# Half gathers of expert rows on every second partition, and twelve gathers in two parts

**Trace summary.** One profiled execution on the slowest core, in us unless ns is written; L12 is line 12 of the kernel. 1 busy time (PEld: TensorE's weight loads), 2 busy tenths in 40 slices (PEclk: granted clock), 3 DMA queues, 4 the chain that ended last, 5 costly groups with the idle time before them and its releaser, 6 DMA issues. The chain is left out here.

```text
span 2014.5 us, 23919 instructions; the slowest of 8 cores (1987.7 to 2014.5 us)
## 1 busy us (share of the span) xinstructions
PE 1760.8 (87%) x9345; PEld 1272.0 (63%) x9345; DVE 1133.8 (56%) x2079; ACT 696.5 (35%) x1141; POOL 108.5 (5%) x132
## 2 busy tenths in 40 slices
PE   6999999999999999999999899999979955544444
PEld 5877777787777877777778687777745431121111
DVE  5565476586877676466577576863143510074333
ACT  4333445354344442444545334542132110011101
POOL 0000000000000000000000000001000010014321
PEclk7999999999999999999999888899978976665555
DMA  5874367767886794457677975425899999989997
GB/s 191 293 263 168 125 237 247 260 229 256 289 294 259 245 342 171 158 177 256 225 251 240 305 274 218 185 87 173 302 336 340 342 337 344 340 231 292 344 333 286
DMA packets 74816, 515.87 MB, mean 256 GB/s; under 512 B 8688, under 2 KB 9088, under 8 KB 14544
## 3 DMA queue, kind: packets, MB, share of 16 engines
q1 hardware_dynamic: 59696, 422.44, 59.5%
q0 software_dynamic: 15008, 91.91, 14.5%
HBM read 511.95 MB, written 2.36 MB: 255 GB/s over the span
## 5 line engine op out<-in xcount | busy, mean ns | idle before, releaser
L2216 DVE TENSOR_TENSOR pool_r<-pool,pool_r 128x1024 fp32r<-128x1024 f32 x352 | 414.7, 1220 | 160.0 <-ACT pool_r L1744 157.1
L1744 ACT CAST pool_r<-pool 128x1024 fp32r<-128x1024 f32 x352 | 351.4, 1051 | 298.0 <-DMA pool<-in_stream_dram 287.2
L307 PE MATMUL ps<-pool_r,h_r 128*128 128x512 f32 x1056 | 437.3, 414 | 9.2 <-DVE pool_r L2216 7.8
L308 PE MATMUL ps<-pool_r,h_r 128*128 128x512 f32 x1056 | 419.5, 397 | 0.0
L309 PE MATMUL ps<-pool_r,act_r 128*128 128x512 f32 x1024 | 405.8, 396 | 0.0
L307 PEld LDWEIGHTS ps<-pool_r,h_r 128*128 128x128 f32 x1056 | 203.4, 193 | 85.3 <-issue 39.7
L308 PEld LDWEIGHTS ps<-pool_r,h_r 128*128 128x128 f32 x1056 | 203.6, 193 | 40.0 <-issue 1.5
L309 PEld LDWEIGHTS ps<-pool_r,act_r 128*128 128x128 f32 x1024 | 196.1, 192 | 42.8
L364 DVE SCALAR_TENSOR_TENSOR wsmall<-pool,cols,wsmall 128x512 f32<-128x512 f32 x240 | 180.2, 751 | 31.0 <-DMA pool<-in_stream_dram 24.2
L1404 PE MATMUL ps<-pool,z 128*32 128x512 f32 x800 | 128.4, 749 | 57.6 <-DMA pool<-in_stream_dram 54.0
L309 PE MATMUL ps<-pool_r,z_r 128*128 128x512 f32 x352 | 141.1, 401 | 0.0
(11 more groups left out here) (498 smaller groups left out, 2335.8 us busy)
## 6 DMA issues: line engine op xcount, KB each, us to landing
pool<-in_stream_dram SPq DMA_DIRECT2D x400, 1024.0 KB, 7.5
r<-in_w_ple_dram POOLq DMA_DIRECT2D x8, 512.0 KB, 8.8
act<-in_w_uq_dram POOLq DMA_DIRECT2D x6, 576.0 KB, 11.1
act<-in_w_ukv_dram POOLq DMA_DIRECT2D x4, 768.0 KB, 10.9
act<-in_x_dram SPq DMA_DIRECT2D x4, 512.0 KB, 11.4
act<-in_x_dram POOLq DMA_DIRECT2D x4, 512.0 KB, 8.2
first_layer<-act POOLq DMA_DIRECT2D x1, 2048.0 KB, 15.0
act<-first_layer POOLq DMA_DIRECT2D x4, 512.0 KB, 10.2
```

The costliest lines, as they stand in the source:

```text
L307: pe.matmul(out, lhs[0], rhs[0], start=start, stop=False)
L308: pe.matmul(out, lhs[0], rhs[1], start=False, stop=False)
L1744: sc.copy(pool_r[:, RAW + w % HIGH, :], pool_f[:, i % RAW, :]).then_inc(half_high, 1)
L2216: dve.tensor_tensor(pool_r[:, i % RAW, :], pool_f[:, i % RAW, :], pool_r[:, RAW + w % HIGH, :], ALU.subtract).then_inc(half_low, 1)
```

**Old kernel.**

- runs, us: 2122.82, 2003.74, 1999.96; median 2003.74
- profiled execution: 2016.33 us; span of its slowest core (core 5) 2014.5 us
- spans of the cores: 1987.7 to 2014.5 us
- busy share of the span on core 5: PE 87%, DVE 56%, ACT 35%, GpSimd 5%
- read from memory on core 5: 511.95 MB, 255 GB/s over the span
- queue of GpSimd's DMAs (q0, the gathers among them): 91.91 MB of 515.87 MB
- VectorE at L3052 waits for down rows: 113.5 us, mostly for a DMA
- TensorE at L1719 waits for up rows: 92.8 us, 76.7 us of it for a DMA

**Reference program.**

```
sv, si = top_k(s, 16)                       # 128 sub-keys, two halves, 8 heads
cand_s = sv[:, :, 0, :, None] + sv[:, :, 1, None, :]
best_s, best_j = top_k(cand_s, 16)
eid = take_along_axis(cand_i, best_j)       # (token, head, 16)
g = softmax(best_s)
act = gelu(einsum('thkd,td->thk', expert_down[eid], tb))
out = einsum('thk,thkd->td', g * act, expert_up[eid])
```

**Change tried.** The first twelve gathers come in two parts, not eight: there are four more buffers, in `h` and `r2`. The first part of a gather writes its 64 rows to the even partitions, the second part to the odd ones (`[half:P:2]`). Since experts and gate weights stand in the order of two blocks of 64, two matmuls with a permuted identity (`to_rows`) put them into the interleaved order after the second choice: `expert_all` for the whole gathers, `selT[:, 1]` for the gate weights. GpSimd waits for `placed` ahead of the first whole gather. The odd buffers of the stream now count on semaphores of the ring (`raw_full`, with `full_before`) in place of their own.

```diff
+        GBUFS = BUFS + 4
+        to_rows = act[:, 5120:5120 + P]
+
+        def gather_buf(i):
+
+            i %= GBUFS
+            return buf(i) if i < BUFS else (h, r2)[(i - BUFS) // 2][:, (i - BUFS) % 2 * PIECE:][:, 0:PIECE]
...
-        own_full = [sem(f"high_full{i // 2}") if i % 2 else piece_full[i // 2] for i in range(BUFS)]
+        own_full = [raw_full[i // 2] if i % 2 else piece_full[i // 2] for i in range(BUFS)]
...
+                    pool.tensor_copy(to_rows.rearrange("p (i h) -> p i h", h=2), ident[:, :].rearrange("p (h i) -> p i h", h=2)).then_inc(tables_made, 1)
...
-                    def gather(g, rows, of=expert):
+                    def gather(g, dst, offsets):
                         kind, tok = GATHERS[g]
-                        pool.indirect_dma_start(out=buf(g % BUFS)[rows], out_offset=None, in_=t["down" if kind == "down" else "up"],
-                                                in_offset=bass.IndirectOffsetOnAxis(ap=of[0:rows.stop - rows.start, tok:tok + 1], axis=0)).then_inc(gathered[g % BUFS], 16)
+                        pool.indirect_dma_start(out=dst, out_offset=None, in_=t["down" if kind == "down" else "up"],
+                                                in_offset=bass.IndirectOffsetOnAxis(ap=offsets[:, tok:tok + 1], axis=0)).then_inc(gathered[g % GBUFS], 16)
                     for half in range(2):
                         pool.wait_ge(experts_ready, half + 1)
-                        for g in range(BUFS):
+                        for g in range(GBUFS):
                             if half == 0:
-                                pool.wait_ge(own_used[g], loads_before(g) + own_loads(g))
-                            gather(g, slice(half * P // 2, (half + 1) * P // 2), (expert, expert_late)[half])
-                    for g in range(BUFS, len(GATHERS)):
-                        kind0, tok0 = GATHERS[g - BUFS]
+                                if g < BUFS:
+                                    pool.wait_ge(own_used[g], loads_before(g) + own_loads(g))
+                                elif g == BUFS:
+                                    pool.wait_ge(gate_full, 2)
+                            gather(g, gather_buf(g)[half:P:2], (expert, expert_late)[half][0:P // 2])
+                    pool.wait_ge(placed, 1)
+                    for g in range(GBUFS, len(GATHERS)):
+                        kind0, tok0 = GATHERS[g - GBUFS]
                         if kind0 == "down":
                             pool.wait_ge(dots_made, 2 * tok0 + 2)
                         else:
                             pool.wait_ge(up_done, tok0 + 1)
-                        gather(g, slice(0, P))
+                        gather(g, gather_buf(g), expert_all)
...
+                    def place():
+
+                        pe.wait_ge(chosen, 1)
+                        pe.matmul(ps[:, 7, OWN:2 * OWN], to_rows, selT[:, 0, :], start=True, stop=True)
+                        pe.matmul(ps[:, 7, 2 * OWN:3 * OWN], to_rows, selT[:, 2, :], start=True, stop=True).then_inc(placed_full, 1)
                     for tok in range(OWN + LAG):
                         if tok < OWN:
                             repeat_row(tok)
+                        if tok == 0:
+                            place()
...
-                        sc.activation(hid_cols[:, tok, tok:tok + 1], hidden[:, tok:tok + 1], ACT.Copy, scale=selT[:, 2, tok:tok + 1]).then_inc(hid_made, 1)
+                        sc.activation(hid_cols[:, tok, tok:tok + 1], hidden[:, tok:tok + 1], ACT.Copy, scale=selT[:, 1, tok:tok + 1]).then_inc(hid_made, 1)
...
                     choose(1)
+                    dve.drain().then_inc(chosen, 1)
+                    dve.wait_ge(placed_full, 1)
+                    dve.tensor_copy(expert_all, ps[:, 7, OWN:2 * OWN]).then_inc(placed, 1)
+                    chain(dve, "dve", dve.tensor_copy(selT[:, 1, :], ps[:, 7, 2 * OWN:3 * OWN]))
```

More of the change, by code:

```diff
@@ L180 @@
 RING, W_AT, A_AT, RING_DONE, RING_SPLIT = layer_order()
+RAW_LOADS = [sum(i % 2 == 0 and i % RAW // 2 == r for i in range(len(RING))) for r in range(RAW // 2)]
 W_HALF = [W_AT[l, q, half][0] for l in range(DEPTH) for q in range(SLOTS) for half in range(2)]
@@ L676, in build_program @@
         expert_late = z[:, 8928:8960].bitcast(U32)
+        expert_all = z[:, 8960:8992].bitcast(U32)
         dots = z[:, 8832:8896].rearrange("p (n e) -> p n e", e=2)
@@ L703, in loads_before, with full_before @@
             return 0 if i % 2 else (3 if i < PIECES else 1)
+        def full_before(i):
+            return RAW_LOADS[i // 2] if i % 2 else loads_before(i)
         def own_loads(i):
@@ L834, in build_program @@
         experts_ready = sem("experts_ready")
+        chosen, placed_full, placed = sem("chosen"), sem("placed_full"), sem("placed")
         tables_made = sem("tables_made")
@@ L840, in build_program @@
         result = sem("result")
-        gathered = [sem(f"gathered{i}") for i in range(BUFS)]
-        own_full = [sem(f"high_full{i // 2}") if i % 2 else piece_full[i // 2] for i in range(BUFS)]
+        gathered = [sem(f"gathered{i}") for i in range(GBUFS)]
+        own_full = [raw_full[i // 2] if i % 2 else piece_full[i // 2] for i in range(BUFS)]
         own_used = [sem(f"high_used{i // 2}") if i % 2 else piece_used[i // 2] for i in range(BUFS)]
@@ L1400, in in_piece @@
                         i, n_ = piece(c, j)
-                        pe.wait_ge(own_full[i], 16 * (loads_before(i) + n_ + 1))
+                        pe.wait_ge(own_full[i], 16 * (full_before(i) + n_ + 1))
                         for q in range(PIECE_KT):
@@ L1695, in _ @@
                     score_keys(1)
-                    pe.wait_ge(tables_made, 2)
+                    pe.wait_ge(tables_made, 3)
                     pe.wait_ge(x2_scaled, 2)
@@ L1716, in weigh_up @@
                         pe.wait_ge(hid_made, tok + 1)
-                        pe.wait_ge(gathered[i % BUFS], 16 * (i // BUFS + 2))
+                        pe.wait_ge(gathered[i % GBUFS], 16 * (i // GBUFS + 2))
                         for g in range(GROUPS):
-                            mm = pe.matmul(ps[32 * g:32 * g + 32, 6, :], hid_cols[:, tok, :], buf(i)[:, g * CHUNK:(g + 1) * CHUNK],
+                            mm = pe.matmul(ps[32 * g:32 * g + 32, 6, :], hid_cols[:, tok, :], gather_buf(i)[:, g * CHUNK:(g + 1) * CHUNK],
                                            start=(tok == 0), stop=(tok == OWN - 1), tile_position=(0, 32 * g))
                         mm.then_inc(up_done, 1)
+                    def place():
+                        pe.wait_ge(chosen, 1)
+                        pe.matmul(ps[:, 7, OWN:2 * OWN], to_rows, selT[:, 0, :], start=True, stop=True)
+                        pe.matmul(ps[:, 7, 2 * OWN:3 * OWN], to_rows, selT[:, 2, :], start=True, stop=True).then_inc(placed_full, 1)
                     for tok in range(OWN + LAG):
@@ L3042, in _ @@
                     choose(1)
+                    dve.drain().then_inc(chosen, 1)
+                    dve.wait_ge(placed_full, 1)
+                    dve.tensor_copy(expert_all, ps[:, 7, OWN:2 * OWN]).then_inc(placed, 1)
+                    chain(dve, "dve", dve.tensor_copy(selT[:, 1, :], ps[:, 7, 2 * OWN:3 * OWN]))
                     for tok in range(OWN):
                         i = GATHER_AT["down", tok]
-                        dve.wait_ge(gathered[i % BUFS], 16 * (i // BUFS + 2))
+                        dve.wait_ge(gathered[i % GBUFS], 16 * (i // GBUFS + 2))
                         for e in range(2):
@@ L3051, in _ @@
                                 dve.wait_ge(dots_made, u - 1)
-                            dve.tensor_tensor_reduce(junk[u % 2], buf(i)[:, e * 1024:(e + 1) * 1024], ps[:, 2 * (u % 3):2 * (u % 3) + 2, :].rearrange("p b n -> p (b n)"),
+                            dve.tensor_tensor_reduce(junk[u % 2], gather_buf(i)[:, e * 1024:(e + 1) * 1024], ps[:, 2 * (u % 3):2 * (u % 3) + 2, :].rearrange("p b n -> p (b n)"),
                                                      1.0, 0.0, ALU.mult, ALU.add, dots[:, tok, e:e + 1]).then_inc(dots_made, 1)
```

**After the run.** Run time went down by 0.6%.

| | before | changed |
|---|---|---|
| median, us | 2006.02 | 1995.8 |
| fast runs against fast runs | 1 | 0.994, 95% interval 0.9915 to 0.9964 |
| span of the slowest core in the profile, us | 2014.5 (core 5) | 1995.1 (core 0) |
| first gather issued on that core, us | 1790.26 | 1780.65 |

The medians are of twelve executions of each kernel. In two of the twelve of the changed kernel (2117.82 and 2176.78 us) the cores of one die show a granted clock of 0.777 to 0.86 where the others show 0.90 to 0.91; the ratio is of the executions without such a slowdown.

The account below looks back on a forecast made before the run. Bound: memory traffic of the expert stage. Twelve halves to 1810.6 us, then 60.8 MB from 1812.8 to 1993.3, 12 us before 2005.45; forecast 1991 us, 8 in 10 between 1980 and 2005.

Parts of the forecast that it names:

- The memory traffic sets the end: Expert stage: the chain of waits closes with gathers landing at 2005.45 us; about 9 us of untouched work follow.
- Spreading the rows lifts the rate of half gathers to that of whole ones: Half gathers: 204 to 207 GB/s on 64 neighbouring partitions should become 337 GB/s on every second partition.
- the forecast's sum: Gathers: 6.29 MB take 18.7 us, to 1810.6; the other 60.8 MB start at 1812.8, take 180.5 us, to 1993.3.
- Door 1: The DMA port swizzle: Writes of gathers: partitions 0 to 63 reach only 8 of 16 DMA ports; every second partition would reach all.
- GpSimd issues half gathers faster than their data come: Gather issue: GpSimd needs 1.17 us a gather against 1.55 us of data for a half, so it keeps ahead.
- Twelve half gathers before the second choice are needed: First parts: twelve halves last to 1810.6 us, late experts come at 1811.05; eight would run dry near 1804.
- An idle stretch of 2.2 us before the second parts' data: Between first and second parts: first data end at 1810.6 us, the other data start at 1812.8.
- The placing: After the second choice: two small matmuls and two copies, some 3 us, pass while twelve second halves are queued.
- The forecast's way to slower: Half gathers: low rate belongs to 64-row gathers as such; 24 at 207 GB/s end 9 us later, 2012 us; chance 0.12.
- the second half of the experts as given: Second choice of experts: the late experts were taken to be there at 1811.05 us, with data starting near 1792.

**Why the prediction was right, and what it missed.**

The forecast was 1991 us, 12 us off the end of the stage; measured were 1995.8 us and a gain of about 12 us (7 to 17). Of the 4.8 us between the two times 2.3 lie in the kernel before, whose median was 2003.74 us over the three executions known then and 2006.02 us over twelve.

Some words for what follows: a half gather brings 64 of the 128 rows of a gather, its first part after the first choice of experts and its second part after the second choice. The late issue is that of the first of the second parts. Times of the stage are means of the eight cores of one profile.

The main cause, shown: half gathers that write 64 neighbouring partitions move 204 to 212 GB/s with the DMA engines fully busy; the same gathers on every second partition move 358 GB/s (first parts) and 300 GB/s (second parts) on the slowest core. With the rows put back to neighbouring partitions, and the same instructions on every engine, the time from the late issue to the last landing rose from 182.7 us to 197.0 us (193.6 us in the kernel before), and the whole kernel stood at 1.002 of the one before instead of 0.994.

- The memory traffic sets the end: right. In both kernels the chain of waits closes with a gather that lands some 9 us before the end, and the saved time appears ahead of that landing.
- Spreading the rows lifts the rate of half gathers to that of whole ones, 337 GB/s: right in kind, but each of the two parts differs. The first parts ran faster, 358 GB/s over 17 us on the slowest core and up to 434 GB/s for 3 us on another. That by itself saved little, since by the forecast's sum they would have landed ahead of the second choice at 337 GB/s too. The second parts ran slower: over the 20 us that begin 2 us after the late issue the eight cores moved 324 GB/s on average. Why they stay below the first ones with the DMA engines busy is not shown. The whole gathers behind them ran at 337 to 343 GB/s, which all but made up for it: from the late issue to the last landing the forecast had 182.2 us, and measured are 182.7 us, after 193.6 us before.
- The Trainium skill, page "SBUF — State Buffer", section "Door 1: The DMA port swizzle", gives about 218 GB/s as the limit of eight ports and 436 GB/s as that of sixteen. The trace agrees on both where stretches are long enough: 204 to 213 GB/s over 18 to 20 us for 64 neighbouring partitions, whichever half (single stretches of 5 us read up to 226), and at most 434 GB/s for spread ones. That ports are what lies behind it no run here tells apart from another limit of the same partitions.
- GpSimd issues half gathers faster than their data come: right, one every 1.25 us in the first batch and every 1.20 us in the second, against 1.46 us of data at 358 GB/s.
- Twelve half gathers before the second choice are needed because eight would run dry 12 us after the first data: right. With eight on spread partitions the DMA engines stood still for 8.5 us, and from first issue to last landing the stage took 212.5 us, where twelve took 206.0 us and the kernel before 216.3 us. Twelve buffers with only eight gathers in two parts changed little (210.9 us).
- An idle stretch of 2.2 us before the second parts' data: undersized; it was some 4 us on the slowest core, because the first parts came faster.
- The placing (two matmuls and two copies that put experts and gate weights into the new order) hides behind the queued second parts: right. It was put at some 3 us, from no row, and took 1.9. On the slowest core the last step of the choice ends at 1801.93 and the copies at 1803.85. VectorE's first dot product starts at 1806.59. The row names no releaser, but the first of the second parts was issued at 1801.44 and took 5.0 us to land, so the dot product had its rows from 1806.4 on. Lines of VectorE, core 0:

```profile
1801.72 0.21 DVE L3025 STREAM_TRANSPOSE z<-z 64x32 f32<-64x32 f32 x1
1803.57 0.19 DVE L3072 CAST z<-ps 128x32 uint32<-128x32 f32 x1 [1.64 <-PE ps L1746]
1803.67 0.18 DVE L3073 COPY z<-ps 128x32 f32<-128x32 f32 x1
1806.59 1.22 DVE L3083 CUSTOM_DVE_ANT_0 act<-pool,ps 128x1024 f32<-128x1024 f32 x1 [2.74 <-issue]
```

- The forecast's way to slower, that the low rate belongs to gathers of 64 rows as such, with the end 9 us later: it did not come, since spread gathers of 64 rows reach 434 GB/s. Its price was too high as well: twelve gathers in two parts on neighbouring partitions, which keep the low rate, took 4.2 us more than the kernel before from first issue to last landing. The forecast had priced the whole gathers behind them at 337 GB/s; on core 0 they ran at 391 GB/s for 10 us and then at 344.
- Missed: the forecast took the second half of the experts as given, some 21 us after the first gather. On cores 1 and 3 of the changed kernel it came after 30.3 and 28.9 us, and there the stage took 213.6 and 211.5 us; on the other six it took 203.8 us on average. So the gain in the mean of eight is 10.3 us, and not the 12.5 us of these six. A part of their 12.5 us is not the change's either: on them the second choice came after 21.2 us on average, in the kernel before after 22.7. From the late issue on, which leaves the choice out, the gain is 10.9 us.

**What to carry to other kernels.**

When a transfer must write only half of the partitions, try rows spread over the whole range and not one half (here every second partition, the only spread that was tried), and look at the rate beside the DMA share: here a share of 1.0 at 207 GB/s was not the limit of the memory, as half gathers on every second partition came at 358 GB/s. Then ask what the faster transfer will wait for next: with eight gathers in two parts only 3.8 of the 10.3 us came, as the DMA engines stood idle until the second choice; the four more filled that wait. A change of 10 us at the end of a kernel of 2000 us is read from the stage on every core, from its first issue to its last landing, because on the slowest core the start of the stage moved by 10 us between two profiles.

**What the runs showed that was not expected.**

Whole gathers run at 423 GB/s in some stretches already in the kernel before, just twice the rate of its half gathers, and then settle at 338 GB/s. Core 1 of the kernel before, the second parts first:

```profile
1787.00:1807.00 20.00, 8.55 (x30) 2.32 (x30) 10.29 (x17) 3.65 (x9) 11.13 (x13) 0.51 1.01 212
...
1812.00:1822.00 10.00, 6.17 (x24) 1.46 (x24) 4.38 (x9) 1.18 (x4) 3.70 (x4) 0.50 1.01 423
1822.00:1955.00 133.00, 63.65 (x256) 15.44 (x260) 51.85 (x88) 13.04 (x44) 40.42 (x44) 0.56 0.99 338
```

So the rows show two levels: one near 430 GB/s (half of it for 64 neighbouring partitions), and for most of the time one near 340 GB/s. The second is not a matter of gathers: on core 5 of the kernel before the DMA engines moved 341 GB/s from 1640 to 1760, ahead of any gather, and 428 GB/s from 1775 to 1780. What sets it is not shown.

VectorE stalls in the second choice on some cores while gathers run, and the profile names no instruction of the core as the releaser. Core 1 of the changed kernel, timeline of VectorE, the lines with a long wait:

```profile
1776.66 0.69 DVE L2994 COPY z<-ps 64x512 f32<-64x512 f32 x1 [2.91 <-remote]
...
1782.74 0.88 DVE L2979 MAX8 z<-z 64x8 f32<-64x128 f32 x4 [2.09 <-remote]
1786.39 0.09 DVE L2982 MATCH_VALUE_LOAD z<-z 64x8 f32 x1 [2.76 <-remote]
```

These waits add up to 7.8 us on this core and 5.3 us on core 3. With twelve parts on neighbouring partitions two cores had such waits too (5.4 and 3.3 us), with eight parts on spread partitions one core (3.0 us; 2.2 us with twelve buffers), and the kernel before none in its one profile. So they do not need the spreading. All four kernels that have them also have the placing and the new semaphores; whether any of that brings them, one profile of the kernel before cannot say. What causes them stays open.
